# Moving the output normalisation into the recurrence, and four smaller reorderings in a two-block kernel

## The diff under test

- `normalise` is a new stream: tiles 3, 4, 2, 5, 1 and 6 are normalised and gated once both directions have added to them and the front is through. It uses the two decay buffers for its squares and its row of z, and the masked buffer for the gain. Tiles 0 and 7 stay where all eight were.
- `modulated_row` is a stream that goes on beside the first half's rows.
- `front` makes the product of k with itself ahead of the next decay, and adds the pack of a tile behind the lower triangle of the next one, in one piece instead of two.
- `substitute` adds its rows in three pieces instead of four, behind two turns instead of four.
- `prepare` issues its load of k and v before it waits for the solved blocks.
- In the projections the squares of up to four tiles are one ScalarE instruction with a VectorE reduction, and the scaling is one VectorE product, where both were one ScalarE instruction per tile.

```diff
-    def modulated_row(self, row, spread, gain, index, free):
+    def modulated_row(self, row, spread, gain, index, free, done):
...
+        yield
         for h in range(2):
...
-        return [st.dve_done]
+            yield
+        done.append(st.dve_done)
...
                 held.append(b)
-                one = self.add("qkv_square", "qkv", act=len(part), bank=self.bank[b], bank_free=bank_free, full=self.full(b),
+                n = len(part)
+                one = self.add("qkv_square", "qkv", act=1, dve=1, bank=self.bank[b], bank_free=bank_free, full=self.full(b),
                                pieces=[acc[:, t:t + P] for t in part], silu=silu, free=row_free, width=width,
-                               squares=[(row[:, t0 + k, :], self.bank[b][:, k * P:(k + 1) * P], norms[r][:, t0 + k:t0 + k + 1])
-                                        for k in range(len(part))])
+                               y=self.bank[b][:, 0:n * P], square=row[:, t0:t0 + n, :], total=norms[r][:, t0:t0 + n])
                 yield
             if held:
-                st = self.add("qkv_root", "qkv", act=1, dve=1, root=norms[r][:, 0:len(tiles)], squared=one.act_done,
+                st = self.add("qkv_root", "qkv", act=1, dve=1, root=norms[r][:, 0:len(tiles)], summed=one.dve_done,
                               bias=tiny[:, 1:2] if j < 4 else tiny[:, 0:1], tiny_ready=tiny_ready)
                 root_done = st.dve_done
                 yield
-            for n, b in enumerate(held):
-                t0 = 4 * n
-                st = self.add("qkv_scale", "qkv", act=len(tiles[t0:t0 + 4]), root_done=root_done,
-                              scaled=[(row[:, t0 + k, :], self.bank[b][:, k * P:(k + 1) * P], norms[r][:, t0 + k:t0 + k + 1])
-                                      for k in range(len(tiles[t0:t0 + 4]))])
...
+                st = self.add("qkv_scale", "qkv", dve=1, root_done=root_done, dst=row[:, 4 * k:4 * k + n, :],
+                              y=self.bank[b][:, 0:n * P].rearrange("p (t c) -> p t c", c=P),
+                              root=norms[r][:, 4 * k:4 * k + n].unsqueeze(2).to_broadcast([P, n, P]))
+                scaled = st.dve_done
+                self.release(b, st.dve_done)
                 yield
             for t0 in range(0, len(tiles), 4) if j >= 8 else ():
...
+            def pack(q, slot, L, done):
+                nonlocal masked_free
+                j, packed_tile, pack_free = packed.next()
+                st = self.add("pack", "front", pool=1, dve=1, L=L, lower=done, masked=masked, masked_free=latest(masked_free),
...
+                written[q].append(token)
+
+            made = None
             for n, (q, slot, d, t) in enumerate(jobs):
                 while len(begun) <= n:
                     while lower.busy():
                         yield
                     begin()
-                if n + 1 < len(jobs) and len(begun) == n + 1 and not lower.busy():
-                    begin()
                 while t not in turned_ready:
                     yield
                 i, L, decayed = begun[n]
                 b2, f2 = self.take()
+                st = self.add("lower_square", bank=self.bank[b2], bank_free=f2, full=self.full(b2), turned=turned_ready[t],
+                              kT=[kT[:, t, h * P:(h + 1) * P] for h in range(DH)])
+                if n + 1 < len(jobs) and len(begun) == n + 1 and not lower.busy():
+                    begin()
                 one = self.add("lower", "front", dve=4, L=L, decayed=decayed, ready=latest(self.gates_ready),
-                               bank=self.bank[b2], bank_free=f2, full=self.full(b2), turned=turned_ready[t],
-                               kT=[kT[:, t, h * P:(h + 1) * P] for h in range(DH)],
-                               beta=[self.beta[:, t, DH * d + h:DH * d + h + 1] for h in range(DH)])
+                               bank=self.bank[b2], full=st.full, beta=[self.beta[:, t, DH * d + h:DH * d + h + 1] for h in range(DH)])
                 self.release(b2, one.dve_done)
                 lowers[d][t] = (i, L, one.dve_done)
+                if made:
+                    pack(*made)
+                made = (q, slot, L, one.dve_done)
+                if slot == 3:
+                    pack(*made)
+                    made = None
+                if n + 1 == len(jobs):
+                    made_all.append(masked_free)
                 yield
...
+        def normalise():
+            sq, zr = (x[:, :, :].rearrange("p h c -> p (h c)") for x in decays.slots)
+            z_free = None
+            for t in [x for k in range(NT // 2 - 1) for x in (NT // 2 - 1 - k, NT // 2 + k)]:
+                while t not in whole or made_all == []:
+                    yield
+                if z_free is None:
+                    z_free = ready = latest(*decays.free)
+                    norm = masked[:, 0, :]
+                    self.add("row_load", src=broadcast(a["o_norm_2"], P), dst=norm, free=latest(made_all[0]), sem="in_norm")
+                    norm_landed = self.count("in_norm", 16)
+                o = o_sb[:, t, :]
+                st = self.add("onorm", "onorm", act=1, dve=7, o=o, o3=o.rearrange("p (h d) -> p h d", h=DH), sq=sq,
+                              sq3=sq.rearrange("p (h d) -> p h d", h=DH), stat=ostat[:, :], norm_landed=norm_landed,
+                              root=ostat[:, :].unsqueeze(2).to_broadcast([P, DH, P]), zr=zr, z_free=z_free,
+                              norm=norm.unsqueeze(1).to_broadcast([P, DH, P]), sem="in_zdelta",
+                              landed=self.count("in_zdelta", 16), src=s["z"][t * P:(t + 1) * P, :],
+                              stored=self.z_stored, ready=latest(whole[t], ready, free))
+                z_free = [st.dve_done]
+                self.normed[t] = st.dve_done
                 yield
 
         def substitute():
...
-                for _ in range(4 if q else 1):
+                for _ in range(2 if q else 1):
                     yield
...
-                for rows in ((1, 2, 3, 4, 5, 6), (7, 8, 9, 10), (11, 12, 13), (14, 15)):
+                for rows in ((1, 2, 3, 4, 5, 6, 7, 8), (9, 10, 11, 12), (13, 14, 15)):
...
         def prepare(d, t):
+            i, kvt, kv_free = kv[d].next()
+            self.add("kv_load", src=s["qkv"][t, :, DW:3 * DW], kv=kvt[:, :], kv_sem=f"in_kv{d}",
+                     kv_free=latest(kv_free, self.qkv_stored))
+            landed = self.count(f"in_kv{d}", 16)
             while t not in inners[d]:
                 yield
...
-            i, kvt, kv_free = kv[d].next()
-            landed = self.count(f"in_kv{d}", 16)
...
+                if not first:
+                    whole[t] = o_ready[t]
...
-        for work, n in ((turning, 2), (making, 2 * 4), (solving, 1), (turning, 2), (solving, 1)):
+        for work, n in ((turning, 2), (making, 4), (solving, 1), (turning, 2), (solving, 1)):
             for _ in range(n):
                 next(work)
         self.streams = [[turning], [making], [solving]] + [[prepare(d, t) for t in order[d]] for d in range(2)] + \
-                       [[recur(d, t) for t in order[d]] for d in range(2)]
+                       [[recur(d, t) for t in order[d]] for d in range(2)] + [[normalise()]]
...
-        gain_ready = self.modulated_row(gain, spread, a["g_post_mix_2"], 2, free)
-        self.post_ready = self.modulated_row(self.post, spread, a["g_post_ffn_2"], 5,
-                                             latest(free, gain_ready, self.total(*[f"bank{b}" for b in range(8)])))
+        gain_ready, self.post_ready = [], []
+
+        def modulated_rows():
+            yield from self.modulated_row(gain, spread, a["g_post_mix_2"], 2, free, gain_ready)
+            yield from self.modulated_row(self.post, spread, a["g_post_ffn_2"], 5,
+                                          latest(free, gain_ready, self.total(*[f"bank{b}" for b in range(8)])), self.post_ready)
...
+                done = self.normed.get(tile)
+                if done is None:
+                    i, zr, z_free = z.next()
...
+                    done = st.dve_done
                 yield
                 b, bank_free = self.take()
                 st = self.add("turn_split", "onormT", act=1, dve=1, bank=self.bank[b], bank_free=bank_free, full=self.full(b),
-                              pieces=[o[:, k * P:(k + 1) * P] for k in range(4)], ready=[st.dve_done], free=free,
+                              pieces=[o[:, k * P:(k + 1) * P] for k in range(4)], ready=[done], free=free,
...
-        self.streams = [[rows(0, ready[0])]]
+        self.streams = [[rows(0, ready[0])], [modulated_rows()]]
         self.finish_background()
...
-        elif kind == "expand":
+        elif kind == "kv_load":
             for token in st.kv_free:
                 w.wait_ge(*token)
             sp.dma_start(st.kv, st.src).then_inc(sems[st.kv_sem], 16)
...
-            for dst, y, total in st.squares:
```

(63 more changed lines are left out.)

## The program it belongs to

```python
qkv = jax.nn.silu(depthwise_conv(p[..., Q_OFF:Z_OFF], conv_qkv))
q, k, v = (split_heads(a) for a in jnp.split(qkv, 3, axis=-1))
gates = dn_gates(p[..., GATE_OFF:POOL_OFF], a_log, dt_bias)
o, s_f, s_b = bidirectional_delta(l2_normalize(q), l2_normalize(k), v, gates, s0_f, s0_b)
z = split_heads(p[..., Z_OFF:GATE_OFF]).astype(jnp.float32)
o = rms_norm_2(o, o_norm) * jax.nn.silu(z)
dn_out = o.reshape(*h.shape[:-1], DN_WIDTH).astype(h.dtype)
pool_out = pool_mixer(p[..., POOL_OFF:], pool_w, pool_scale, rows)
y = jnp.concatenate([dn_out, pool_out], axis=-1) @ w_out
...
# in gated_delta_rule, per chunk n
v_new = u_n - jnp.einsum('bhck,bhkv->bhcv', w_n, s)
s_new = s * jnp.exp(gl_n)[..., None, None] + jnp.einsum('bhck,bhcv->bhkv', kd_n, v_new)
o_n = (jnp.einsum('bhck,bhkv->bhcv', qd_n, s) + jnp.einsum('bhij,bhjv->bhiv', a_n, v_new))
```

## The kernel as it stood

| what | before |
| --- | --- |
| median of three runs | 4305.19 us |
| profiled execution, its own time | 4311.44 us |
| its span | 4309.6 us |
| TensorE (PE) matmul busy | 3712.2 us (86%) |
| VectorE (DVE) busy | 1972.2 us (46%) |
| ScalarE (ACT) busy | 1251.3 us (29%) |
| GpSimd (POOL) busy | 298.4 us (7%) |
| mean granted TensorE clock | 0.919 |

### One profiled run, no edit

How to read it: one execution, slowest core, us unless ns; L and a number is a source line. 1 busy time by engine, 2 the same in 40 slices (tenths; PEclk the granted TensorE clock), 3 DMA queues, 4 the chain that set the end, 5 groups by cost and what they waited for, 6 DMA issues and landing times.

```text
span 4309.6 us, 44218 instructions
## 1 busy us (share of the span) xinstructions
PE 3712.2 (86%) x17841; PEld 3044.9 (71%) x17841; DVE 1972.2 (46%) x3406; ACT 1251.3 (29%) x2062; POOL 298.4 (7%) x374
## 2 busy tenths in 40 slices
PE   7799999898578999999998678576785689999998
PEld 5577877777365788888876566465775568877876
DVE  5654243444564533333343545444555544444542
ACT  3133232233323322322232443221121222223321
POOL 1000000000000000000000000034331000000000
PEclk9889898899789999999999899788897899999999
DMA  3512111111243533333333211211112332233322
GB/s 110 88 52 64 43 56 57 48 51 57 79 162 121 187 133 127 142 113 132 117 118 114 70 66 56 71 57 40 28 37 75 111 98 79 82 116 125 98 91 76
DMA packets 147920, 382.05 MB, mean 89 GB/s; under 512 B 46734, under 2 KB 49539, under 8 KB 147716
## 3 DMA queue, kind: packets, MB, share of 16 engines
q1 hardware_dynamic: 125204, 305.07, 21.7%
q0 software_dynamic: 22512, 74.14, 5.9%
HBM read 325.07 MB, written 54.07 MB: 88 GB/s over the span
## 4 chain that ended last, share of the span: by engine, by line
PE 51%; DVE 10%; DMA 4%; ACT 4%; issue 3%; POOL 2%; POOLq 0%; SPq 0%; DVEq 0%; ACTq 0%
PE bank L1844 32%; PE bank L1925 12%; PE bank L1849 4%; DMA scratch_x<-x 1%; DVE acc L2539 1%; PE bank L1855 1%; DVE wlo L2297 1%; ACT whi L2061 1%; DMA x<-scratch_x 1%; DMA conv<-scratch_conv 1%; DVE prod L2650 0%; DVE X L2653 0%; PE bank L1913 0%; PE bank L1941 0%; PE bank L1940 0%
## 5 line engine op out<-in xcount | busy, mean ns | idle before, releaser
L2297 DVE TENSOR_TENSOR wlo<-raw,whi 128x1024 fp32r<-128x1024 f32 (+1 forms) x421 | 504.2, 1202 | 979.5 <-ACT whi L2061 977.6
L1844 PE MATMUL bank<-half_hi,whi 128*128 128x512 f32 x1672 | 667.8, 399 | 16.8 <-DVE h_lo L2327 8.9
L1844 PE MATMUL bank<-half_hi,wlo 128*128 128x512 f32 x1672 | 664.0, 397 | 0.0
L1844 PE MATMUL bank<-half_lo,whi 128*128 128x512 f32 x1672 | 663.0, 397 | 0.0
L2061 ACT ACTIVATE whi<-raw 128x1024 fp32r<-128x1024 f32 (+1 forms) x421 | 433.9, 1036 | 572.0 <-PE bank L1925 273.1
L1844 PE MATMUL bank<-h_hi,whi 128*128 128x512 f32 x1032 | 420.7, 408 | 3.0 <-DVE h_lo L2423 1.6
L1844 PE MATMUL bank<-h_hi,wlo 128*128 128x512 f32 x1032 | 412.7, 400 | 0.0
L1844 PE MATMUL bank<-h_lo,whi 128*128 128x512 f32 x1032 | 411.7, 399 | 0.0
L1844 PEld LDWEIGHTS bank<-half_hi,whi 128*128 128x128 f32 x1672 | 316.3, 189 | 91.3 <-issue 19.3
L1844 PEld LDWEIGHTS bank<-half_lo,whi 128*128 128x128 f32 x1672 | 316.6, 189 | 74.8 <-issue 0.5
L1844 PEld LDWEIGHTS bank<-half_hi,wlo 128*128 128x128 f32 x1672 | 315.6, 189 | 72.7
(11 more groups left out here) (378 smaller groups left out, 5436.3 us busy)
## 6 DMA issues: line engine op xcount, KB each, us to landing
raw<-in_t_ffn_in_dram SPq DMA_DIRECT2D x88, 512.0 KB, 4.5
raw<-in_t_up_dram SPq DMA_DIRECT2D x88, 512.0 KB, 3.5
raw<-in_t_mod_dram SPq DMA_DIRECT2D x48, 512.0 KB, 3.6
raw<-in_t_ffn_out_dram SPq DMA_DIRECT2D x44, 512.0 KB, 3.6
raw<-in_t_down_dram SPq DMA_DIRECT2D x44, 512.0 KB, 3.5
raw<-in_t_glu_dram SPq DMA_DIRECT2D x32, 512.0 KB, 3.5
raw<-in_t_qk_dram SPq DMA_DIRECT2D x24, 512.0 KB, 3.5
scratch_x<-x POOLq DMA_DIRECT2D x24, 512.0 KB, 4.8
```

Source lines behind the costliest of these rows:

```text
L1844: done = pe.matmul(out, lhsT, rhs, start=n == 0, stop=n == len(terms) - 1)
L2297: dve.tensor_tensor(st.lo, st.raw, st.hi.bitcast(F32), ALU.subtract).then_inc(sems["weight_dve"], 1)
```

## Measured

The edit hardly moved the run time (-0.15%).

| | before | after |
| --- | --- | --- |
| median of 20 runs | 4305.05 us | 4298.80 us |
| lowest to highest | 4297.16 to 4315.14 us | 4290.20 to 4303.60 us |
| ratio, 95% interval | | 0.9985 (0.9978 to 0.9992) |
| span of the profiled execution | 4309.6 us | 4291.1 us |
| VectorE busy | 1972.2 us | 1999.6 us |

The change gained about 6 us, where 30 had been forecast. The two profiled executions differ by 18.5 us, three times as much as the medians. Part of that is spread between executions: the first instruction of the changed stages, VectorE's memset of a small tile after the z projection, already starts 7.3 us earlier in the trace after (2401.12 against 2408.42 us), behind the same instructions in the same order on every engine. So stages are compared from here on each from its own start.

The account below looks back on a forecast made before the run. The prediction took waiting on chains across engines, not any one engine, to bound the kernel where the change acts. It summed 23 + 9 + 18 - 20 = 30 us faster, 4275 us, range 4252 to 4296.

Parts of the forecast that it names:

- Behind the recurrence, 45 us shrink to 22, and three weight blocks lose 9 us: From last state update to w_out projection: 23 us gained; its first three weight blocks, 29.3 us, need 18: another 9 gained.
- A third of the waits for loads in the delta rule goes, 18 us: Delta rule: POOL's waits of 36.4 us for solved blocks and 19.8 for k and v lose about a third, 18 us.
- The steps stay as long as they were: Delta rule's steps: tacit; the prediction's sum has no term for a change in their length.
- The six moved normalisations cost 20 us: Between the last recurrence steps: half to two thirds of 7.35 us each, 22 to 29 us, taken as 20 for idle time.
- ScalarE's queue holds VectorE through the square root: Each moved normalisation holds VectorE 12 us, 72 against 50 gained, giving 4327 us; chance of slower 0.06.
- The projections do not change: Projections: ScalarE loses short copies, VectorE gets reductions and products, TensorE does not wait; 0, give or take 8 us.

## Afterwards

### Why the prediction was wrong

The change was forecast to gain 30 us (4275 us, range 4252 to 4296) and gained 6 (4298.80 us). The main cause is a side effect that the forecast did not have: the front and the substitution, with fewer pieces and turns, shifted the turns of the streams, so that the backward direction of the delta rule ran one turn behind the forward one (3 of 20 pairs of vn updates side by side on VectorE, where the kernel before had 16). With the turn counter alone moved, so that the directions ran side by side again, and all work of the change kept, the kernel took 4254.53 us, 44 us less, and the delta rule 512.4 us instead of 562.7. The same move of the counter without any normalising inside the delta rule gave 26.5 us (4290.94 to 4264.45 us). What stays open is how much of this belongs to the pairing and how much to other neighbours that moved with it: the counter moves the whole order, no run separated them, and two kernels with all 20 pairs side by side still took 326.2 and 336.0 us from the first to the eighth pair of tiles.

Step by step:

- *Behind the recurrence, 45 us shrink to 22, and three weight blocks lose 9 us.* Right. The first w_out product came 20.2 us behind the last state update, and the three blocks took 20.7 us instead of 29.3; together 33.6 us were gained against 32 forecast.
- *A third of the waits for loads in the delta rule goes, 18 us.* The size came out, the source did not. The delta rule's first expansion came 18.7 us earlier, but the waits for solved blocks and for k and v only fell from 56.2 to 50.7 us. The gain came from the front: GpSimd had masked its first four tiles for packing 23.0 us after the stage's first load instead of 39.4, because a tile's pack no longer stood between two lower triangles. With the old front and substitution put back, the first expansion was again at 59.6 us.
- *The steps stay as long as they were.* This tacit step failed: the sum has no term for it. The seven steps from the first to the eighth pair of tiles (one tile of each direction is a pair) took 354.7 us instead of 339.6, and 332.7 with the old front and substitution, 326.2 with the turns in step. A count of the stretch's busy time could not show it: TensorE was busy for 258.0 us in the 354.7 and 244.2 us in the 326.2, about the same three quarters.
- *The six moved normalisations cost 20 us.* This term failed too: it was too small for the order that the kernel had, and lay below the 22 to 29 us of its own working. Leaving them out took 35.2 us from the last part of the delta rule and gave back 23.9 behind it. In the kernel before, with its directions mostly side by side, the same six cost 20.9 us, and with the turns in step 20.9 again: the forecast's number is near that of an order the changed kernel no longer had, by luck rather than by its working, which did not ask for the order. Six times the 4.3 us that one takes on VectorE are 26 us; one normalisation also waited 4.75 us for its row of z, which none did in step.
- *ScalarE's queue holds VectorE through the square root.* This was the way to 4327 us, and it did not happen. VectorE waited 0.27 us for each root. The trace shows the table load of 1.28 us at 3256.36, ahead of the root at 3260.30. The Trainium skill, in "ScalarE: Activation LUTs", What ACT_TABLE_LOAD costs, gives about 1283 ns for the load; the trace agrees with 1.28 us. The load was over before VectorE had the sums ready, so it cost the chain nothing there. What the load back to the exponentials' tables cost is not shown; with the turns in step it ended right where an exponential began (1.28 us from 3189.92, the exponential at 3191.21). In the changed kernel 42 of the 113 table loads have less than 0.1 us of idle time before and behind them together, so a switch of tables cost ScalarE 1.28 us there and no more.
- *The projections do not change.* They gained 3.7 us, within the 8 allowed.

Part of why a normalisation costs more out of step is to be read in VectorE's timeline of the changed kernel (start us, us, engine, line, operation, idle before):

```profile
3257.92 0.69 DVE L2756 TENSOR_TENSOR o_sum<-o_sum,bank 128x512 f32<-128x512 f32 x1
3258.64 0.69 DVE L2764 TENSOR_TENSOR A<-o_sum 128x512 f32<-128x512 f32 x1
...
3262.27 0.69 DVE L2778 TENSOR_TENSOR o_sum<-o_sum,A 128x512 f32<-128x512 f32 x1
3262.88 0.68 DVE L2719 TENSOR_TENSOR W<-W,bank 128x512 f32<-128x512 f32 x1
3263.47 0.68 DVE L2756 TENSOR_TENSOR o_sum<-o_sum,bank 128x512 f32<-128x512 f32 x1
3264.19 0.69 DVE L2764 TENSOR_TENSOR A<-o_sum 128x512 f32<-128x512 f32 x1
...
3267.80 0.69 DVE L2778 TENSOR_TENSOR o_sum<-o_sum,A 128x512 f32<-128x512 f32 x1
3268.41 0.68 DVE L2719 TENSOR_TENSOR W<-W,bank 128x512 f32<-128x512 f32 x1
```

and in that of the kernel with the turns in step:

```profile
3176.85 0.69 DVE L2757 TENSOR_TENSOR o_sum<-o_sum,bank 128x512 f32<-128x512 f32 x1 [0.20 <-PE bank L2096]
3177.58 0.89 DVE L2765 TENSOR_TENSOR A<-o_sum 128x512 f32<-128x512 f32 x1
...
3181.40 0.69 DVE L2779 TENSOR_TENSOR o_sum<-o_sum,A 128x512 f32<-128x512 f32 x1
3182.01 1.28 DVE L2720 TENSOR_TENSOR W<-W,bank 128x512 f32<-128x512 f32 x2
3183.20 0.69 DVE L2765 TENSOR_TENSOR A<-o_sum 128x512 f32<-128x512 f32 x1
...
3186.82 0.69 DVE L2779 TENSOR_TENSOR o_sum<-o_sum,A 128x512 f32<-128x512 f32 x1
3187.43 1.29 DVE L2714 TENSOR_TENSOR C<-tri,decay 128x512 f32<-128x512 f32 x2
```

Out of step, the second W, which TensorE needs for the next products, stands behind both normalisations and ends 11.2 us after the sum ahead of the first one began (3269.09 against 3257.92). In step, both W are done behind one normalisation, 6.4 us after the sum ahead of it began (3183.29 against 3176.85), and only the decay matrices stand behind the other. VectorE takes its instructions in the order given: the sum at 3263.47 runs only when the first normalisation is through. The Trainium skill, in "PSUM — Partial Sum Buffer", Engine vs sequencer instructions, says that VectorE's queue is strict first in, first out, and the trace agrees: the W at 3268.41 starts behind the last product of the second normalisation (3267.80). With each normalisation moved two or three turns on, into places where VectorE had been idle for 4.2 to 5.5 us, the last part of the delta rule took 153.1 us instead of 164.6. TensorE's matmuls waited for W products for 16.1 us in that part of the changed kernel (longest 8.1) and for 12.5 us in step (longest 4.2); with the normalisations moved into the gaps, or left out, they did not wait for one at all. This and the wait for z do not add up to the 14 us between the two prices; the rest was not traced.

### What to carry to other kernels

Where a program plans the order of work for all engines by turns, a change that drops or adds one turn anywhere can move the neighbours of everything behind it: two independent chains that hide each other's round trips can fall out of step, and that can cost nearly all that the change gains (the same work gained 49 us with the directions in step and 6 us with them a turn apart). So compare the order of instructions of each engine before and after, and look whether the pairs still stand side by side, before a price is put on the rest.

Work moved onto an in-order engine inside a chain is priced by what stands right behind it in that engine's order, not by the engine's busy share: VectorE was busy for 93.0 of the last 164.6 us, and six normalisations of 4.3 us each (3258.64 to 3262.96 us), 26 us together, cost 21 us in step, 24 out of step but moved into gaps, and 35 out of step where they first stood.

### What was not expected of the hardware

Two things about measuring stand out. The same kernel before gave 4297.16 to 4315.14 us in 20 runs, a spread three times the gain that was measured, and one pair of profiled executions differed by 7.3 us ahead of any changed code; only stages measured from their own start, and medians, could be used. And in the last part of the delta rule the granted clock was lower in the fastest order than in the slower one (0.85 over 143.0 us with the turns in step, 0.91 over 164.6 us in the changed kernel). In the seven steps before it was 0.88 in step and 0.86 in the changed kernel, but 0.85 with the old front and substitution, whose steps were short too (332.7 us). So the clock does not explain the gain.

The clock did move with the normalisations. In the last part it was 0.96 without them and 0.91 with them out of step, and 0.92 and 0.85 in step, and TensorE's busy time for the same products rose from 117.7 to 126.7 us and from 108.2 to 117.4 us. Part of their price may thus be slower matmuls; no run separates it. As the rise is about the same in both orders, it does not explain why one price is 35.2 us and the other 20.9.
